# Attention of two mixers: the weight copy ahead of the minima, the rotation behind the pair's steps, the last projection unit released earlier

**Trace summary.** One profiled execution on the slowest core, in us unless ns is written; L12 is line 12 of the kernel. 1 busy time (PEld: TensorE's weight loads), 2 busy tenths in 40 slices (PEclk: granted clock), 3 DMA queues, 4 the chain that ended last, 5 costly groups with the idle time before them and its releaser, 6 DMA issues.

```text
span 2778.4 us, 32445 instructions
## 1 busy us (share of the span) xinstructions
PE 2495.2 (90%) x13553; PEld 1718.2 (62%) x13553; DVE 1251.2 (45%) x1908; ACT 956.1 (34%) x1526; POOL 77.7 (3%) x79
## 2 busy tenths in 40 slices
PE   9898787877998888878987989999999999988998
PEld 7642222226742233227875877888888888887887
DVE  5520000017621000007565565675667577566774
ACT  5420000006520000004445444554455465434653
POOL 0000000001000000001000000000200000011000
PEclk9999999998999999998998999999999999999999
DMA  7299999994489999999323434555545555544452
GB/s 276 107 379 412 424 428 428 428 391 167 157 370 418 425 426 426 428 380 257 113 86 99 157 126 165 158 191 195 178 152 183 197 179 185 166 149 149 152 195 70
DMA packets 230946, 692.63 MB, mean 249 GB/s; under 512 B 36465, under 2 KB 136769, under 8 KB 207120
## 3 DMA queue, kind: packets, MB, share of 16 engines
q1 hardware_dynamic: 229008, 686.24, 66.4%
q0 software_dynamic: 1792, 4.31, 0.5%
HBM read 687.10 MB, written 5.28 MB: 249 GB/s over the span
## 4 chain that ended last, share of the span: by engine, by line
PE 64%; DMA 16%; DVE 12%; ACT 5%; issue 2%; SPq 1%; PEld 0%; POOL 0%; DVEq 0%; POOLq 0%; ACTq 0%; PEldq 0%
PE accumulators L551 25%; PE accumulators L1829 13%; PE accumulators L3422 12%; DMA weight_ring<-in_moe_w_gate 8%; DMA weight_ring<-in_moe_w_up 6%; PE accumulators L3423 6%; DVE weight_lows L284 3%; DMA weight_ring<-in_moe_w_down 2%; ACT weight_highs L275 1%; PE accumulators L1705 1%; ACT arena L2738 1%; SPq L439 1%; DVE arena L2758 1%; PE accumulators L2804 0%; DVE small L1026 0%
## 5 line engine op out<-in xcount | busy, mean ns | idle before, releaser
L284 DVE TENSOR_TENSOR weight_lows<-weight_ring,weight_highs 128x1024 fp32r<-128x1024 f32 (+1 forms) x504 | 609.1, 1233 | 395.9 <-ACT weight_highs L275 391.3
L275 ACT CAST weight_highs<-weight_ring 128x1024 fp32r<-128x1024 f32 (+1 forms) x504 | 513.4, 1043 | 284.5 <-PE accumulators L551 264.3
L1829 PE MATMUL accumulators<-weight_ring,arena 128*32 128x512 f32 x1984 | 453.6, 619 | 91.1 <-DMA weight_ring<-in_moe_w_gate 49.6
L3422 PE MATMUL accumulators<-xT_halves,weight_highs 128*128 128x512 f32 x1408 | 494.1, 397 | 1.4 <-DVE xT_halves L835 1.4
L3423 PE MATMUL accumulators<-xT_halves,weight_lows 128*128 128x256 f32 x1408 | 392.9, 279 | 0.0
L1829 PEld LDWEIGHTS accumulators<-weight_ring,arena 128*32 128x32 f32 x1984 | 129.1, 114 | 406.0 <-issue 405.7
L551 PE MATMUL accumulators<-weight_highs,arena_halves 128*128 128x512 f32 x1040 | 333.6, 398 | 7.1 <-issue 3.9
L551 PE MATMUL accumulators<-xT_halves,weight_highs 128*128 128x256 f32 (+2 forms) x1584 | 308.8, 296 | 12.6 <-DVE xT_halves L1054 4.8
L3422 PEld LDWEIGHTS accumulators<-xT_halves,weight_highs 128*128 128x128 f32 x1408 | 264.6, 188 | 65.2 <-issue 2.0
L551 PEld LDWEIGHTS accumulators<-xT_halves,weight_highs 128*128 128x128 f32 (+2 forms) x1584 | 257.7, 200 | 21.0 <-issue 12.4
L3423 PEld LDWEIGHTS accumulators<-xT_halves,weight_lows 128*128 128x128 f32 x1408 | 265.4, 188 | 0.0
(11 more groups left out here) (452 smaller groups left out, 2241.7 us busy)
## 6 DMA issues: line engine op xcount, KB each, us to landing
weight_ring<-in_moe_w_up SPq DMA_DIRECT2D x64, 2048.0 KB, 18.1
weight_ring<-in_moe_w_gate SPq DMA_DIRECT2D x60, 2048.0 KB, 17.8
weight_ring<-in_moe_w_down SPq DMA_DIRECT2D x56, 2048.0 KB, 17.8
weight_ring<-in_ffn_w_gate SPq DMA_DIRECT2D x44, 1024.0 KB, 5.4
weight_ring<-in_ffn_w_up SPq DMA_DIRECT2D x44, 1024.0 KB, 5.3
weight_ring<-in_ffn_w_down SPq DMA_DIRECT2D x44, 1024.0 KB, 4.9
weight_ring<-in_l_w_in SPq DMA_DIRECT2D x38, 1024.0 KB, 5.1
weight_ring<-in_moe_w_down SPq DMA_DIRECT2D x32, 512.0 KB, 13.3
```

What stands on the lines that cost most here:

```text
L275: act.copy(p.high(), p.raw()).then_inc(self.high_ready, 1)
L284: dve.tensor_tensor(p.low(), p.raw(), p.high().bitcast(F32), ALU.subtract).then_inc(self.low_ready, 1)
L1829: last = pe.matmul(acc[e * CAP:(e + 1) * CAP, half * BANK:(half + 1) * BANK], tokens, stream.slot(first + e)[:, c * D + half * BANK:c * D ...
L3422: pe.matmul(acc, high, m.xT_r[:, c, :, :].rearrange("p k t -> p (k t)"), start=(c == 0), stop=False, skip_group_check=True)
```

**Old kernel.**

| | us |
|---|---|
| median of three runs | 2785.48 |
| the profiled execution's own time | 2780.2 |
| its span | 2778.4 |
| even attention, first to last pair (about 1332 to 1511 in the span) | 179 |
| selected attention, first to last pair (about 2483 to 2578) | 95 |

**Task.**

```python
def even_layer(x, mem_n, cos, sin, ...):
    h = rms_norm_2(x, norm_g)
    (nq, nkc, nvc, nks, nvs, nkw, nvw, ng, nz, mq, mk, mv, mz, eq, ez) = _split(h @ w_in, EVEN_SPLITS)
    kc = nsa_compress(rot(nkc), pe_k, w1_k, w2_k)
    vc = nsa_compress(heads(nvc), pe_v, w1_v, w2_v)
    a_out = nsa_attention(rot(nq), kc, vc, rot(nks), heads(nvs), rot(nkw), heads(nvw), gates)
    b_out = moba_attention(rot(mq), rot(mk), heads(mv))
    m_out = memory_attention(heads(eq), mem_n, w_mem_kv)
    y = jnp.concatenate([a_out * jax.nn.silu(nz), b_out * jax.nn.silu(mz),
                         m_out * jax.nn.silu(ez)], axis=-1) @ w_out
    return x + y
# third block, layer 1
    proj = h @ c_w_in[i]
    q, k, v, qi, ki, wi = jnp.split(proj, c_cuts, axis=-1)
    attn = dsa_attention(...)          # index scores, top-k keys, softmax with a bias, times v
    y = attn @ c_w_out[i]
```

**Change tried.** Four things are changed. In `limit` of both stages, `move_vector(i)` is called from inside `limit(i + 1)`, after `masked` and ahead of the minima (in the selected stage ahead of L3771, too). The rotation of units 4 and 5 of the even stage is done after `weigh`, `gate` and `low` of its quarter instead of ahead of them. ACT moves the last even unit out ahead of `high(9)`. PE waits for that unit ahead of the first output chunk, and no longer ahead of `score(11)`; the wait ahead of `score(12)`, which reads that unit, is new.

```diff
-    def limit(self, dve, s, i, link):
+    def limit(self, dve, s, i, link, between=None):
...
         dve.sem_inc(s["masked"], 1)
+        if between:
+            between()
         lb = least[:, 2:6].rearrange("p (b t) -> p b t", b=2)
...
-            pe.wait_ge(s["scalar_freed"], proj.scalar_count[EQ_EZ])
             for i in range(early, apart):
                 if i + 1 < apart:
+                    if i + 1 == apart - 1:
+                        pe.wait_ge(s["scalar_freed"], proj.scalar_count[EQ_EZ])
                     heads.score(pe, s, i + 1)
+                if i == early:
+                    pe.wait_ge(s["scalar_freed"], proj.scalar_count[EQ_EZ])
                 chunk(2 * (i - early))
...
                     else:
+                        if (u, k) == (n - 1, 3):
+                            proj.leave_scalar(act, s, n - 1)
                         heads.high(act, s, i)
...
-            proj.leave_scalar(act, s, n - 1)
...
-                if u > 0 and k == (1 if proj.kinds[u - 1] == "swapped" else 0):
+                swapped = u > 0 and proj.kinds[u - 1] == "swapped"
+                if u > 0 and k == (1 if swapped else 0) and not (swapped and u >= first):
                     proj.leave_vector(dve, s, u - 1, rotary)
...
                     if k % 2 == 0:
-                        heads.limit(dve, s, i + 1, link)
-                        heads.move_vector(dve, s, i, link)
+                        heads.limit(dve, s, i + 1, link, lambda: heads.move_vector(dve, s, i, link))
...
                         heads.gate(dve, s, i)
                         heads.low(dve, s, i)
+                        if swapped and k == 1:
+                            proj.leave_vector(dve, s, u - 1, rotary)
...
                 if i + 1 < apart:
-                    heads.limit(dve, s, i + 1, link)
-                heads.move_vector(dve, s, i, link)
+                    heads.limit(dve, s, i + 1, link, lambda: heads.move_vector(dve, s, i, link))
+                else:
+                    heads.move_vector(dve, s, i, link)
```

**Forecast.** The loop of DVE and ACT was taken to set the period, with the copies off it. Even stage +4.3, selected +2.1 and +2.55 make +9.0 us on a median of 2785.5: 2794.5, likeliest case's range 2791.4 to 2798.7.

**After the run.** About level: a run takes 0.41% more time than it did.

The changed kernel takes **2792.96 us** (median of 12 runs, 2790.32 to 2804.49) where the kernel before, timed beside it, takes 2782.75. The ratio is 1.0041 with a 95% interval of 1.0031 to 1.0051, that is 11.4 us slower (8.6 to 14.2); the medians lie 10.2 apart. The forecast was 2794.5, 9.0 above the kernel before. That kernel ran 2.7 us under the median on which the forecast stood, so the time was met to 1.5 us partly by chance: it is the difference that tests the forecast.

What follows compares the result with a forecast made beforehand.

Steps and rivals of the forecast that it cites:

- copies, even, to exponentials(10): Even stage, limits 1 to 10: moved copies delay the minima, 1.01 us per compressed pair, 0.70 otherwise; together +9.1 us.
- rotation, on top of the copies: Even stage: each of two rotations, now behind low, saves 0.5 us as ACT's high and cast run beside it; -1.1.
- exponentials(10) in the even stage: Even stage up to exponentials of pair 10: copies +9.1 and rotation -1.1 make them 8.0 us later.
- exponentials(10) to (11): Even output projection: last unit out earlier, first chunk 4.7 us earlier, of which 4.4 are left at exponentials(11).
- exponentials(11) to (12): Even output projection: limit(12) carries copy(11), +0.70 us.
- selected, to exponentials(3): Selected stage: limits 1 to 3 carry 0.70 us each for the moved copy, +2.1.
- selected, from there to the last answer: Selected stage's end: limit 5 costs 2.56 us waiting for turn(4), limits 6 and 7 add 1.40, less 1.4: +2.55.
- the upper bound: Moved copies: durations plus gaps, 1.01 us per compressed pair and 0.70 otherwise; from below 0.84 and 0.56.
- the prediction's sign with PE's waits: Sign of being right: PE's waits move from L2804 (answer) to L2772 (turn) with about the same total.
- rival (c): PE's clock falls to 0.56 in two more stretches that end last, 2.6 us each: +14, 2799.7 us; chance 0.12.
- rival (b): New order spares PE's idleness before 2548 to 2554, so the clock gives some back: about +5, 2790.5 us; chance 0.16.
- The first rival: PE's waits for copies, rotations and last unit are the price and go, 23.4 us in all: 2762 us; chance 0.10.

Runs made afterwards that it cites:

- copies_even: The kernel before with the copies ahead of the minima in the even stage only: ratio 1.0042, even stage 186.44 us (+10.97).
- copies_selected: The kernel before with the copies ahead of L3771 and the minima in the selected stage only: ratio 1.0024, selected stage 100.20 us (+6.82).

**Why the forecast held, point by point.**

| step | forecast us | measured us | from |
|---|---|---|---|
| copies, even, to exponentials(10) | +9.1 | +9.35 | copies_even |
| rotation, on top of the copies | -1.1 | -0.53 | after less copies_even (alone: +1.78) |
| exponentials(10) in the even stage | +8.0 | +8.82 | after |
| exponentials(10) to (11) | -4.4 | -3.21 | after |
| exponentials(11) to (12) | +0.7 | +0.71 | after |
| from there to the last answer | 0 | -0.62 | after |
| selected, to exponentials(3) | +2.1 | +2.12 | after |
| selected, from there to the last answer | +2.55 | +2.11 | after |

**The copy ahead of the minima** cost what the upper bound said, the copies and one more gap: 1.03 to 1.05 for 1.01, 0.71 for 0.70, 0.35 for 0.3. The choice of the upper bound was right because the gap of 0.14 to 0.15 us that stood between the read and the minima now stands on either side of the copy (1358.91 to 1359.06, 1359.93 to 1360.08). In the prediction's sign with PE's waits a part did not come: in the even stage of the changed kernel they did not move from `answer` to `turn` with the same total, both grew (9.3 to 11.1, 4.9 to 5.6).

**The rotation** is the term that was mis-sized. Its place gave 0.61 and 0.64 in the changed kernel, more than the 0.5 forecast (and 2 x 0.5 is 1.0, not the 1.1 of the sum). What the step left out is PE. It noted that `answer` would wait for a copy behind the rotation, but only to say that the unit's freeing doesn't end last. That wait is 4.86 us in the changed kernel:

```profile
1385.62 0.69 DVE L2627 TENSOR_TENSOR arena<-arena,constants 128x512 f32<-128x512 f32 x1
...
1388.93 0.56 DVE L2784 COPY work<-accumulators 128x384 f32<-128x384 f32 x1
...
1389.91 1.11 PE L2806 MATMUL accumulators<-work,arena 128*64 128x128 f32 x4 [4.86 <-DVEq L2787]
...
1401.42 0.96 DVE L2711 SCALAR_TENSOR_TENSOR arena<-accumulators,constants 128x768 f32<-128x768 f32 x1 [0.71 <-PE accumulators L2698]
```

The rotation's last operation ends at 1386.31, an L284, the read and the copies follow, and PE goes on at 1389.91. Behind it stand the stretches 1390 to 1395 and 1395 to 1400, at 0.50 and 0.57 (the third and fourth line belong to what follows):

```profile
1390.00:1395.00 5.00, 5.00 (x18) 3.58 (x19) 1.43 (x4) 3.38 (x13) 0.00 (x0) 0.50 0.00 0
1395.00:1400.00 5.00, 5.00 (x15) 3.53 (x15) 3.78 (x11) 2.00 (x3) 0.00 (x0) 0.57 0.00 0
1476.00:1482.00 6.00, 6.00 (x19) 4.74 (x20) 2.79 (x4) 1.35 (x2) 0.00 (x0) 0.56 0.00 0
2534.50:2539.50 5.00, 5.00 (x45) 4.56 (x44) 2.71 (x4) 2.24 (x4) 0.00 (x0) 1.00 0.11 19
```

DVE's read then waits 0.71 for PE: with the copies' 1.03 in each pair the loop is later too, so less of PE's delay shows (0.67, and 0.13 behind the second rotation) than the 2.87 of the rotation alone. Behind the second rotation the clock is 0.50 as well, from 1420 to 1430, yet the next read doesn't wait for PE. The rival (c) had this mechanism, at two places that end last, 2.6 us each. It is real, and came at more places than that, but less of it ended last: here 0.67 and 0.13, at the first chunk and at turn(7) what is told below.

**The release** went as worked out up to PE's resumption:

```profile
1470.76 0.40 ACT L2740 ACTIVATE arena<-arena,small 128x128 f32<-128x128 f32 x1 [3.84 <-DVEq L2729]
...
1473.46 0.57 ACT L2597 COPY arena<-accumulators 128x512 f32<-128x512 f32 x1
...
1475.99 0.79 PE L551 MATMUL accumulators<-weight_highs,work_halves 128*128 128x512 f32 x1 [4.78 <-ACT arena L2598]
...
1482.13 0.56 DVE L2784 COPY work<-accumulators 128x384 f32<-128x384 f32 x1 [2.35 <-PE accumulators L2774]
...
1484.07 0.40 ACT L2740 ACTIVATE arena<-arena,small 128x128 f32<-128x128 f32 x1 [0.16 <-DVEq L2729]
```

PE goes on 5.23 us behind exponentials(10), forecast some 5. But the first chunk, from 1475.99, ran at 0.56 (the stretch 1476 to 1482 above) and took 5.44 us where it took 4.06 before, so exponentials(11) gained 3.21 and not 4.4: this term was over-sized by 1.2 us. The step took the chunk's time from one execution in which the clock had come back sooner.

**The selected stage.** DVE's wait ahead of the copy at limit(5), and the exponentials behind it:

```profile
2560.84 0.56 DVE L2784 COPY arena<-accumulators 128x384 f32<-128x384 f32 x1 [3.37 <-PE accumulators L2774]
...
2563.77 0.40 ACT L2740 ACTIVATE arena<-arena,small 128x128 f32<-128x128 f32 x1 [2.46 <-DVEq L3786]
...
2584.45 1.51 PE L2774 MATMUL accumulators<-constants,arena 128*128 128x128 f32 x6 [3.00 <-DVE arena_halves L3799]
```

Between the copy's start and the exponentials lie 2.93 us, as forecast (2554.01 to 2556.94). The Trainium skill (TensorE: Matmul & The Clock Gate, section Architectural detail) has VectorE's queue as strictly first in, first out; the 3.37 us in which DVE stood with the minima queued behind the copy agree, but they don't test the rule by itself, since the program makes each of these steps wait for the one before (`link` in the code). Limit 5 cost only 1.55 in place of 2.56 because the output projection's first chunk took 4.57 us, before 5.46, at a clock that fell later. That looks like rival (b), but the traces don't put it down to the new order: PE's wait in front of the chunk was 3.88 us in both, in copies_selected the same limit cost 2.64, and with the order untouched the step from exponentials(4) to (5) takes 12.66 to 13.87 us from trace to trace. The last line takes part of it away: turn(7) ran at half the clock, 1.51 us for 0.85, behind a wait of 3.00, as it did in all four runs with these copies. So the forecast of 2.55 met 2.11 by gains and losses of the clock that nearly cancel.

**How much of it is luck.** The copies' cost was right in mechanism and size. That the whole came within 1 us of the forecast (+9.93 in the two stages for +8.95) is luck in part. Measured alone, the parts make 10.97 + 1.78 - 4.68 + 6.82 = 14.89; together they cost 9.93, since PE's delay behind a rotation mostly hides behind the copies (2.87 alone, 0.67 with them) and since the clock differs from execution to execution. The -0.62 in the table is such a difference, at turn(13), and so is most of the 1.0 us saved at limit 5.

The first rival, that PE's waits go and take the time with them, is refuted by copies_even: PE's busy share had made its waits look like the price.

**What to carry to other kernels.**

A wait of the busiest engine is a price only if shortening it moves what comes last; when two other engines end each other's idle time in turn, measure their period, gate to gate, and see on which side of a release an operation stands. Where such a loop sets the period, moving an operation ahead of a release costs its length and one more gap in every period, and a wait in front of it is passed to everything queued behind; where the loop has room, only what exceeds the room is paid. Moving a wait that two engines share off that loop (L284 behind the gate) gave 22 us (18 in the two stages), with the same work. Where PE's waits are moved, ask also how long the single wait becomes, since PE's clock behind it may be half.

**What the runs showed of the hardware.**

The same wait of 3.02 us at turn(3) of the selected stage was followed by a granted clock of 0.66 in one run (copies_selected, 2531 to 2536) and by 1.00 in the changed kernel (the stretch 2534.5 to 2539.5 above). At turn(13) of the even stage the wait is 3.30 or 3.31 us in all fourteen traces, and the turn behind it took from 1.09 to 1.97 us. A clock that falls behind a wait of this length is thus no fixed cost of the order. What a fall cost the chain ran here from 0.1 us (behind the second rotation) to 2.9 (behind the first, alone); a forecast can bound it by such rows, but one execution doesn't tell whether it comes.
